# Expert gate and up projections with stationary weights in 128x64 column tiles, token blocks of 96 rows

### Which function is being tuned?

```python
D_MODEL, SEQ, N_EXPERTS, EXPERT_TOP_K, D_EXPERT = 1024, 1024, 32, 2, 512
# every expert's rows are padded to whole blocks of MOE_BLOCK rows
def run_block(args):
    tok, gate, e = args
    xb = hf[tok]                                             # rows of the normed x
    hid = jax.nn.silu(xb @ w_gate[e]) * (xb @ w_up[e])       # (rows, 1024) @ (1024, 512), twice
    return (hid @ w_down[e]) * gate[:, None].astype(xb.dtype)  # (rows, 512) @ (512, 1024)
y = lax.map(run_block, (slot_tok..., slot_gate..., block_expert))
out = jnp.zeros_like(hf).at[slot_tok].add(y.reshape(n_slots, D_MODEL))
x = x + out
```

### What was edited?

The block is 96 rows instead of 128 (`CAP`), so there may be more second blocks (`OVER` 21 instead of 15, and up to 10 more per expert instead of 7). Gate and up swap their operands: a 128x64 piece of the weights is stationary, 96 tokens move, and the outputs come out transposed (features by tokens), alternating between the two halves of the PSUM partitions. The product is then already `hidT`, and the hidden transposes and their copy are gone. TensorE's order becomes gate of n, up of n, token transposes of n+1, down of n. The down weights are laid out with row k*128+p on partition p (four pieces of 4 KB per partition instead of one of 16 KB) to match.

```diff
-OVER = 2 * T // P - 1
-SLOTS = (NE + OVER) * P
+CAP = 96
+MORE = -(-T // CAP) - 1
+OVER = (2 * T - 1) // CAP
+SLOTS = (NE + OVER) * CAP
...
-        xb = [unit(42 + s) for s in range(2)]
-        xbT = [unit(44 + s).rearrange("p (k t) -> p k t", k=KT) for s in range(2)]
-        sg = unit(46)[:, 0:512]
-        hid = unit(46)[:, 512:1024]
-        hidT = unit(47)[:, 0:512].rearrange("p (k t) -> p k t", k=4)
+        xb = [unit(42 + s)[0:CAP, :] for s in range(2)]
+        xbT = [unit(44 + s)[:, 0:KT * CAP].rearrange("p (k t) -> p k t", k=KT) for s in range(2)]
+        sg = unit(46)[:, 0:4 * CAP]
+        hidT = unit(47)[:, 0:4 * CAP].rearrange("p (k t) -> p k t", k=4)
...
-                sp.dma_start(WD[s], I["w_exp_down"][0, ds(e, 1)].rearrange("o (p k) n -> p (o k) n", p=P)).then_inc(d, 16)
+                sp.dma_start(WD[s], I["w_exp_down"][0, ds(e, 1)].rearrange("o (k p) n -> p (o k) n", p=P)).then_inc(d, 16)
...
             def tokens_pe(s, n, ns):
...
-                        m = pe.transpose(banks[q][:, k * P:(k + 1) * P], xb[s][:, 4 * q + k:D:KT], ident[:, :])
+                        m = pe.transpose(banks[q][:, k * CAP:(k + 1) * CAP], xb[s][:, 4 * q + k:D:KT], ident[0:CAP, 0:CAP])
                     m.then_inc(sem("xT_ps"), 1)
+
+            def columns_pe(bank, w, s):
+
+                for f in range(4):
+                    for k in range(KT):
+                        for h in (0, 64):
+                            m = pe.matmul(bank[h:h + 64, f * CAP:(f + 1) * CAP], w[:, k, f * P + h:f * P + h + 64], xbT[s][:, k, :],
+                                          start=(k == 0), stop=(k == KT - 1))
+                return m
 
             def gate_pe(s, n, ns):
                 pe.wait_ge(sem("xbT_ready"), n * 2 + 4)
                 pe.wait_ge(sem("wg0") if s == 0 else sem("wg1"), ns * 16 + 16)
                 pe.wait_ge(sem("sg_ready"), n + 1)
-                for k in range(KT):
-                    m = pe.matmul(banks[2][:, :], xbT[s][:, k, :], WG[s][:, k, :], start=(k == 0), stop=(k == KT - 1))
-                m.then_inc(sem("gate_ps"), 1)
+                columns_pe(banks[2], WG[s], s).then_inc(sem("gate_ps"), 1)
 
             def up_pe(s, n, ns):
...
-                for k in range(KT):
-                    m = pe.matmul(banks[3][:, :], xbT[s][:, k, :], WU[s][:, k, :], start=(k == 0), stop=(k == KT - 1))
-                m.then_inc(sem("up_ps"), 1)
-
-            def hidden_pe(n):
+                columns_pe(banks[3], WU[s], s).then_inc(sem("up_ps"), 1)
+
+            def down_pe(s, n, ns):
                 pe.wait_ge(sem("hid_ready"), n + 2)
-                pe.wait_ge(sem("hidT_ready"), n + 1)
-                for k in range(4):
-                    m = pe.transpose(banks[4][:, k * P:(k + 1) * P], hid[:, k:FE:4], ident[:, :])
-                m.then_inc(sem("hidT_ps"), 1)
-
-            def down_pe(s, n, ns):
-                pe.wait_ge(sem("hidT_ready"), n + 2)
                 pe.wait_ge(sem("wd0") if s == 0 else sem("wd1"), ns * 16 + 16)
                 for h in range(2):
                     pe.wait_ge(sem("y_evac0") if h == 0 else sem("y_evac1"), n + 1)
                     for k in range(4):
-                        m = pe.matmul(banks[5 + h][:, :], hidT[:, k, :], WD[s][:, k, 512 * h:512 * h + 512], start=(k == 0), stop=(k == 3))
+                        m = pe.matmul(banks[5 + h][0:CAP, :], hidT[:, k, :], WD[s][:, k, 512 * h:512 * h + 512], start=(k == 0), stop=(k == 3))
                     m.then_inc(sem("dn_ps"), 1)
 
             def experts_pe(pe, s, n, ns, last=False):
 
+                gate_pe(s, n, ns)
                 up_pe(s, n, ns)
                 if not last:
                     tokens_pe(1 - s, n + 1, ns + s)
-                hidden_pe(n)
-                if not last:
-                    gate_pe(1 - s, n + 1, ns + s)
                 down_pe(s, n, ns)
 
             tokens_pe(0, 0, 0)
-            gate_pe(0, 0, 0)
             blocks(pe, experts_pe)
...
-            def hidden_act(n):
-                act.wait_ge(sem("hidT_ps"), n + 2)
-                act.wait_ge(sem("dn_ps"), n * 2 + 4)
-                act.activation(hidT.rearrange("p k t -> p (k t)"), banks[4][:, :], ACT.Copy).then_inc(sem("hidT_ready"), 1)
+                act.activation(sg, banks[2][:, 0:4 * CAP], ACT.Silu).then_inc(sem("sg_ready"), 1)
...
             def hidden_dve(n):
                 dve.wait_ge(sem("sg_ready"), n + 2)
                 dve.wait_ge(sem("up_ps"), n + 3)
-                dve.wait_ge(sem("hidT_ps"), n + 1)
-                dve.tensor_tensor(hid, sg, banks[3][:, :], ALU.mult).then_inc(sem("hid_ready"), 1)
+                dve.wait_ge(sem("dn_ps"), n * 2 + 4)
+                dve.tensor_tensor(hidT.rearrange("p k t -> p (k t)"), sg, banks[3][:, 0:4 * CAP], ALU.mult).then_inc(sem("hid_ready"), 1)
```

More of the change, by code:

```diff
@@ L255, in program @@
         io4b, io8b = unit(16)[:, 576:580], unit(16)[:, 580:588]
-        io128 = unit(16)[:, 588:620]
-        ioM = unit(16)[:, 620:627]
-        ioO = unit(16)[:, 628:643]
+        io_base = unit(16)[:, 588:620]
+        ioM = unit(16)[:, 964:964 + MORE]
+        ioO = unit(16)[:, 980:980 + OVER]
         e8 = [unit(16)[:, 644 + 64 * i:708 + 64 * i].rearrange("p (i e) -> p i e", i=TT) for i in range(5)]
@@ L265, in program @@
         c32 = [unit(46)[:, 512 + 32 * i:544 + 32 * i] for i in range(5)]
-        cmpb = unit(46)[:, 672:672 + 224].rearrange("p (e m) -> p e m", m=7)
-        cmpo = unit(45)[:, 0:480].rearrange("p (b e) -> p b e", e=NE)
+        cmpb = unit(45)[:, 704:704 + NE * MORE].rearrange("p (e m) -> p e m", m=MORE)
+        cmpo = unit(45)[:, 0:NE * OVER].rearrange("p (b e) -> p b e", e=NE)
         s8 = [unit(46)[:, 896 + 8 * i:904 + 8 * i] for i in range(14)]
         gates = sb("gates", [P, 16])
-        ints = sb("ints", [P, 48], I32)
+        ints = sb("ints", [P, 64], I32)
         slots_i = ints[:, 0:16]
@@ L273, in program @@
         nover_i = ints[:, 24:25]
-        eid_i = ints[:, 25:40]
-        idx = [ints[:, 40 + s:41 + s] for s in range(2)]
-        zint = unit(44)[:, 0:47].bitcast(I32)
+        eid_i = ints[:, 25:25 + OVER]
+        idx = [ints[0:CAP, 62 + s:63 + s] for s in range(2)]
+        zint = unit(44)[0:CAP, 0:NE + OVER].bitcast(I32)
         d_slot = nc.dram_tensor("d_slot", (SLOTS, 1), I32).ap()
@@ L283, in program @@
         WD = [unit(a, 4).rearrange("p (k n) -> p k n", k=4) for a in (34, 38)]
-        xb = [unit(42 + s) for s in range(2)]
-        xbT = [unit(44 + s).rearrange("p (k t) -> p k t", k=KT) for s in range(2)]
-        sg = unit(46)[:, 0:512]
-        hid = unit(46)[:, 512:1024]
-        hidT = unit(47)[:, 0:512].rearrange("p (k t) -> p k t", k=4)
+        xb = [unit(42 + s)[0:CAP, :] for s in range(2)]
+        xbT = [unit(44 + s)[:, 0:KT * CAP].rearrange("p (k t) -> p k t", k=KT) for s in range(2)]
+        sg = unit(46)[:, 0:4 * CAP]
+        hidT = unit(47)[:, 0:4 * CAP].rearrange("p (k t) -> p k t", k=4)
         gainp = small[:, 48:56]
-        ysb = [unit(48 + s) for s in range(2)]
+        ysb = [unit(48 + s)[0:CAP, :] for s in range(2)]
         def blocks(eng, block_of):
@@ L346, in _ @@
             pool.nop().then_inc(*reach("consts_b"))
-            pool.dma_start(d_y[NE * P:SLOTS, :].rearrange("(b p) d -> p b d", p=P),
-                         zeros.rearrange("p (o d) -> p o d", o=1).to_broadcast((P, OVER, D))).then_inc(sem("y_zeroed"), 16)
+            pool.dma_start(d_y[NE * CAP:SLOTS, :].rearrange("(b p) d -> p b d", p=CAP),
+                         zeros[0:CAP, :].rearrange("p (o d) -> p o d", o=1).to_broadcast((CAP, OVER, D))).then_inc(sem("y_zeroed"), 16)
             pool.wait_ge(sem("w1_evac"), 8)
@@ L379, in _ @@
             pool.wait_ge(sem("x_attn"), 4 + 2 * TT)
-            for v, pat, base in ((io32, [[1, NE]], 0), (io4b, [[1, NG]], 8), (io8b, [[1, EPG]], 16), (io128, [[P, NE]], 0),
-                                 (ioM, [[P, 7]], P), (ioO, [[1, OVER]], 0)):
+            for v, pat, base in ((io32, [[1, NE]], 0), (io4b, [[1, NG]], 8), (io8b, [[1, EPG]], 16), (io_base, [[CAP, NE]], 0),
+                                 (ioM, [[CAP, MORE]], CAP), (ioO, [[1, OVER]], 0)):
                 step(pool.iota(v, pat, base=base, channel_multiplier=0, allow_small_or_imprecise_dtypes=True))
@@ L385, in _ @@
             pool.sem_inc(*reach("router_consts"))
-            pool.dma_start(d_slot.rearrange("(p b) o -> p (b o)", p=P), zint).then_inc(sem("slot_zero"), 16)
+            pool.dma_start(d_slot.rearrange("(p b) o -> p (b o)", p=CAP), zint).then_inc(sem("slot_zero"), 16)
             pool.wait_ge(sem("slot_zero"), 16)
@@ L403, in gather_block @@
                 pool.wait_ge(sem("xT_ps"), n * 2 + 2 * lead)
-                pool.dma_start(idx[s], d_slot[ds(n * P, P), :]).then_inc(idx_loaded, 16)
+                pool.dma_start(idx[s], d_slot[ds(n * CAP, CAP), :]).then_inc(idx_loaded, 16)
                 pool.wait_ge(idx_loaded, ns * 16 + 16)
@@ L998, in _ @@
```

(36 more changed lines are left out.)

### What does the profiler show before the change?

One profiled execution on the slowest core, in us unless ns is written; L12 is line 12 of the kernel. 1 busy time (PEld: TensorE's weight loads), 2 busy tenths in 40 slices (PEclk: granted clock), 3 DMA queues, 4 the chain that ended last, 5 costly groups with the idle time before them and its releaser, 6 DMA issues.

```text
span 2137.1 us, 27643 instructions
## 1 busy us (share of the span) xinstructions
PE 1884.2 (88%) x11328; PEld 1157.1 (54%) x11328; DVE 645.4 (30%) x1008; ACT 347.3 (16%) x609; POOL 108.9 (5%) x179
## 2 busy tenths in 40 slices
PE   3999999999982699999999882799999999999990
PEld 2454446999972444668787672344444444444440
DVE  2755774665539520111010113010110110110115
ACT  5023422111111220202111140000000000000002
POOL 2000000000000000000000002100000000000003
PEclk9999998999976799999999965899999999999995
DMA  7151111000063711530000213488788788788736
GB/s 262 30 195 42 30 35 50 8 13 10 5 96 70 252 40 29 196 129 3 0 0 0 118 77 121 145 336 324 302 335 325 303 333 325 305 335 323 304 158 256
DMA packets 99330, 332.24 MB, mean 155 GB/s; under 512 B 21271, under 2 KB 62349, under 8 KB 86157
## 3 DMA queue, kind: packets, MB, share of 16 engines
q1 hardware_dynamic: 83228, 272.21, 35.4%
q0 software_dynamic: 11408, 42.00, 5.3%
q10 hardware_dynamic: 4608, 16.78, 1.9%
HBM read 281.65 MB, written 44.07 MB: 152 GB/s over the span
## 4 chain that ended last, share of the span: by engine, by line
PE 82%; DVE 8%; issue 3%; DMA 2%; ACT 1%; POOL 1%; DVEq 1%; SPq 0%; ACTq 0%; POOLq 0%
PE bank L628 12%; PE bank L1014 11%; PE bank L1021 10%; PE bank L1037 10%; PE bank L932 5%; PE bank L892 5%; PE bank L970 5%; PE bank L799 2%; PE bank L733 2%; PE bank L810 2%; PE bank L962 1%; DVE arena L1818 1%; PE bank L874 1%; DVE arena L1360 1%; PE bank L807 1%
## 5 line engine op out<-in xcount | busy, mean ns | idle before, releaser
L628 PE MATMUL bank<-arena 128*128 128x512 f32 x576 | 251.7, 597 | 5.3 <-ACTq L1116 4.4
L1014 PE MATMUL bank<-arena 128*128 128x512 f32 x512 | 231.1, 605 | 14.7 <-DVE arena L1818 14.7
L1037 PE MATMUL bank<-arena 128*128 128x512 f32 x512 | 225.0, 592 | 0.7 <-ACT arena L1297 0.7
L1021 PE MATMUL bank<-arena 128*128 128x512 f32 x512 | 225.0, 592 | 0.0
L628 PEld LDWEIGHTS bank<-arena 128*128 128x128 f32 x576 | 109.7, 191 | 144.5 <-issue 144.5
L1014 PEld LDWEIGHTS bank<-arena 128*128 128x128 f32 x512 | 95.7, 192 | 129.9 <-issue 108.8
L1037 PEld LDWEIGHTS bank<-arena 128*128 128x128 f32 x512 | 97.2, 190 | 122.9 <-issue 122.0
L1021 PEld LDWEIGHTS bank<-arena 128*128 128x128 f32 x512 | 97.3, 190 | 122.5 <-issue 122.5
L1830 DVE COPY arena<-bank 128x512 f32<-128x512 f32 x32 | 22.1, 692 | 447.0 <-PE bank L1037 447.0
L932 PE MATMUL bank<-arena 128*128 (+1 forms) x1024 | 118.0, 275 | 1.0 <-DVE arena L1696 1.0
L932 PEld LDWEIGHTS bank<-arena 128*128 128x128 f32 x1024 | 116.6, 192 | 2.1 <-issue 1.8
(11 more groups left out here) (293 smaller groups left out, 2197.4 us busy)
## 6 DMA issues: line engine op xcount, KB each, us to landing
arena<-in_w_exp_gate SPq DMA_DIRECT2D x32, 2048.0 KB, 13.8
arena<-in_w_exp_up SPq DMA_DIRECT2D x32, 2048.0 KB, 12.9
arena<-in_w_exp_down SPq DMA_DIRECT2D x32, 2048.0 KB, 8.8
d_y<-arena ACTq DMA_DIRECT2D x32, 512.0 KB, 11.0
arena<-in_w_in SPq DMA_DIRECT2D x18, 512.0 KB, 3.9
d_y<-arena POOLq DMA_DIRECT2D x1, 7680.0 KB, 23.8
arena<-in_x SPq DMA_DIRECT2D x2, 2048.0 KB, 10.0
arena<-in_w_mix_out SPq DMA_DIRECT2D x2, 2048.0 KB, 11.9
```

Of the source, the lines that this page charges most:

```text
L628: m = pe.matmul(banks[2 * s + h][:, :], wring[s][:, k, :], hT[:, k, 512 * h:512 * h + 512], start=(k == 0), stop=(k == KT - 1))
L1014: m = pe.matmul(banks[2][:, :], xbT[s][:, k, :], WG[s][:, k, :], start=(k == 0), stop=(k == KT - 1))
L1021: m = pe.matmul(banks[3][:, :], xbT[s][:, k, :], WU[s][:, k, :], start=(k == 0), stop=(k == KT - 1))
L1037: m = pe.matmul(banks[5 + h][:, :], hidT[:, k, :], WD[s][:, k, 512 * h:512 * h + 512], start=(k == 0), stop=(k == 3))
```

### How fast was the old version?

| | before |
|---|---|
| time, median of 3 runs (us) | 2114.62 (2114.61 to 2118.18) |
| profiled execution, its own time (us) | 2138.7 |
| span of the profile (us) | 2137.1 |
| mean granted TensorE clock (share of full) | 0.927 |
| PE busy (us, share of span) | 1884.2 (88%) |
| DVE busy | 645.4 (30%) |
| ACT busy | 347.3 (16%) |
| DMA packets, MB, mean GB/s | 99330, 332.24, 155 |

### What did the forecast say?

TensorE was taken to bound the expert blocks, with the DMA engines nearly setting the pace. 2,115 us less 109 us over 32 blocks plus 25 us for about one second block gave 2,030 us, range 1,985 to 2,085.

### What happened to the run time?

Run time went down by 5.5%.

| | before | after |
|---|---|---|
| time, median of 4 runs (us) | 2116.4 | 2003.31 (2002.54 to 2006.46) |
| ratio of after to before | | 0.945 (95% interval 0.941 to 0.950) |
| profiled execution, its own time (us) | 2138.7 | 2003.22 |
| PE busy (us, share of span) | 1884.2 (88%) | 1760.8 (88%) |
| instructions | 27643 | 42385 |

A forecast was written before the change was run, and what follows sets the result against it.

The forecast's parts named there:

- What bounds the stage: Expert blocks: TensorE sets the pace at 18.8 us per block, the DMA engines nearly do at 17.7 us.
- 17.7: Expert blocks: us to move 6.3 MB of weights plus 0.8 MB of rows at 400 GB/s, DMA engines never idle.
- The overlap of the halves: Gate and up: 64-column halves overlap, 128 passes of 96 columns at about 42 ns, 5.4 us instead of 7.1 and 7.0.
- two earlier stages: Kernel before: pairs of 64-column halves, 30 to 43 ns a pass moving 64 columns, 55 ns moving 128.
- The rival to that overlap: Gate and up: no overlap in accumulating chains, 10.3 us each, block 28.6, about 2,300 us; chance of slower overall 0.09.
- TensorE's sum: One expert block: gate 5.4, up 5.4, token transposes 1.0 and down 7.0 make 18.8 us.
- The step that was mis-sized: Expert block time: 19.5 us taken over TensorE's 18.8; 32 blocks at 3.4 us less give 109 us.
- The second block: Experts with over 96 rows: about one expected, some 30 us each, unhidden; 25 us in the sum.

The follow-up runs named there:

- halves in turn: Changed kernel with gate and up running all eight steps of the lower 64 columns, then the upper 64, instead of alternating at every step: 2219.4 us in one run.

### Why was the prediction right?

The main cause: with the weights stationary in two 64-column halves that alternate, two float32 passes of 96 columns run side by side in 82.5 ns. Gate and up so fell from 13.8 to 10.7 us per block (from start to start), and the hidden transposes with their waits, 1.2 us, went. TensorE, which was busy for 195.95 of 200 us before and for all of it after, now needs 18.65 us per block instead of 22.85. With the same matmuls ordered half by half, gate and up took 20.45 us and the kernel 2317.1 us instead of 2003.3.

- **What bounds the stage.** The prediction said TensorE, with the DMA engines close behind. That held: TensorE was busy 200 of 200 us at 97% DMA share. With half of down left out, a block took 17.4 us at 403 GB/s, so the transfers' own pace is 17.4 us; 17.7 had been worked out from 328 GB/s at a share of 82%. The new layout of down's weights was not put back alone, but with no wait for a transfer in the changed kernel's blocks it cannot have set their time.
- **The overlap of the halves.** The prediction took 42 ns per pass, between the prices of two earlier stages where such halves moved 64 and 128 columns. Measured: 41.9 ns, and 5.36 us each for gate and up where 5.4 was said. For 128 columns it used 55 ns, from ScalarE's spacing. All 128 passes of that stage together took 8.69 us, 68 ns each, but in the profile of the kernel before the granted clock was 0.50 from 640 to 643 us, where the stage begins, and 0.98 from 643 to 649; at full clock pairs start 109 to 110 ns apart, so 55 was the right reading. The Trainium skill, "TensorEngine Tiling (Array Packing)", section "Key Properties", says that different tiles can load weights and multiply in parallel. The starts 7 ns apart in this trace agree.
- **The rival to that overlap.** Both earlier stages write each output with a single matmul, so it was open whether a chain that accumulates would overlap. The rival said no, at 80 ns per pass "as in full width". It does overlap. A price near 80 exists (82.5 ns between starts inside one half), but only where neighbours are on the same half; and in full width 96 columns cost 112 ns, not 80.
- **TensorE's sum.** 18.8 us per block was said and 18.65 measured: down stayed at 7.03 us, with 512 columns moving for 96 rows as for 128, the hidden transposes and their waits went, and the token transposes (0.97 us to the start of down) covered VectorE's product of 0.56 us.
- **The step that was mis-sized** is the block time. The prediction took 19.5 us where TensorE needed 18.8, because the DMA engines would nearly set the pace. They cost nothing at 97%: a block took 18.65 us. Over 32 blocks the 0.85 us make 27 us, which is the distance from the 2,030 us that was said to the 2,003.3 measured. The other misses (25 us for a second block that cost 22.8, 2,115 us for a kernel before at 2,116.4) nearly cancel.
- **The second block.** One was expected and one ran. The price was worked out at some 30 us but stood in the sum with 25; with 30 the forecast would have been about 2,036. It cost 22.8 us in the trace and 22.3 us when left out. It was cheaper because TensorE waited for no transfer in it. The count of one was a guess that held, which is luck: no row of the kernel before shows how many experts have over 96 rows.

The sum as it came out: 31 block periods at 22.85 - 18.65 = 4.2 us less give 130 us, the first block and the ends 6.4 us more (what is left over between the two stages), less 22.8 us for the second block, 113.8 us in the expert stage, and 113.1 us between the medians.

Neither part does much alone. Halves with blocks of 128 rows took 22.14 us per block (ratio to the kernel before 0.987, 0.979 to 0.995). Blocks of 96 rows with full-width stationary pieces took 22.1 us, since each pass then took 112 ns, and a second block of 24.9 us on top (ratio 0.998, 0.994 to 1.002). With both, the block fell to 18.65 us.

### What carries over to other kernels?

When the moving operand is short (here 96 columns in float32), a full-width stationary piece can cost more than the moving: 112 ns a pass here, against 82.5 ns for a pair of half-width passes that write different halves of the PSUM partitions. The pair does the work of one full-width pass, so that is a quarter less time, but only if the program alternates between the halves at every step; with each half by itself the pair costs 165 ns and the change loses. Find such pairs in an older stage of the same profile, at full clock, and interpolate their price per pass before rewriting. And do not add time for a high DMA share alone: at 97% it cost nothing here. Ask which engine waits, and what the transfers' own pace is (17.4 us against TensorE's 18.65).

### What did the runs show of the hardware?

**Passes overlap across a change of half.** With 16 passes in each half the spacing fell from 82.5 ns to 57 and 26 ns for a few passes at each change, so the mean was 67 ns, not 82.5. With 64 passes in each half it was 80 ns. Runs of other lengths were not tried.

**The clock ahead of the experts has two courses.** In one stretch of the router stage the granted clock was at its half level (1.2 GHz) throughout in some runs, and partly at the full level (2.4 GHz) in others. Busy time of the profiled runs of before and after from 1265 to 1286 us (PE, PEld, DVE, ACT, POOL, clock, DMA share, GB/s):

```profile
1265.00:1286.00 21.00, 21.00 (x102) 21.00 (x102) 5.53 (x8) 5.08 (x5) 0.00 (x0) 0.50 0.43 154
```

```profile
1265.00:1286.00 21.00, 8.38 (x77) 8.27 (x76) 12.35 (x46) 2.81 (x4) 0.00 (x0) 0.74 0.88 351
```

In the first (before) TensorE is busy all through at 0.50; in the second (after) it was busy for 8.4 of the 21 us, at 0.74. The four profiled runs with 0.50 there start the expert stage late, at 1341 to 1348 us (the kernel before, 128 rows, half of down left out, no second block). The four with 0.58 to 0.88 start it early, at 1319 to 1332 us (the changed kernel, halves in turn, half by half, full width). That goes together in all eight; no run shows the clock to be the cause of the whole shift. The times of the kernel before fall into two groups as well, 2116.8 to 2119.2 us and 2132.2 to 2140.4 us beside the first experiments. What decides the course was not found.
